# Finer weave of gate products with attention, and one VectorE instruction for banded attention's bias, scale and maximum

**Profile.** How to read it: one execution, slowest core, us unless ns; L and a number is a source line. 1 busy time by engine, 2 the same in 40 slices (tenths; PEclk the granted TensorE clock), 3 DMA queues, 4 the chain that set the end, 5 groups by cost and what they waited for, 6 DMA issues and landing times. The chain is left out here.

```text
span 4458.9 us, 47186 instructions
## 1 busy us (share of the span) xinstructions
PE 3814.0 (86%) x17646; PEld 2817.5 (63%) x17646; DVE 2082.0 (47%) x3305; ACT 1443.4 (32%) x2501; POOL 73.3 (2%) x62
## 2 busy tenths in 40 slices
PE   6997978899887899769899886999699877898777
PEld 2886977566556688448566565888585535685435
DVE  1766665655443544236555444444433354333263
ACT  2554332243432222132244433222223333223332
POOL 0000000100000000000100000000000010000010
PEclk9998989999998899879999997999797589896688
DMA  7443542211112233443111112222131001230001
GB/s 287 135 128 118 163 149 94 61 58 57 38 48 90 71 94 94 175 162 99 62 52 57 33 61 72 88 92 94 59 93 47 10 10 33 71 95 19 15 5 57
DMA packets 95513, 362.04 MB, mean 81 GB/s; under 512 B 10976, under 2 KB 11232, under 8 KB 93792
## 3 DMA queue, kind: packets, MB, share of 16 engines
q1 hardware_dynamic: 95328, 359.52, 24.8%
HBM read 352.13 MB, written 7.34 MB: 81 GB/s over the span
## 5 line engine op out<-in xcount | busy, mean ns | idle before, releaser
L374 PE MATMUL banks<-h_hi,w_hi 128*128 128x512 f32 (+1 forms) x2808 | 1038.5, 370 | 117.3 <-PEq L571 39.5
L360 DVE TENSOR_TENSOR w_lo<-w_raw,w_hi 128x1024 fp32r<-128x1024 f32 x543 | 664.3, 1224 | 880.7 <-ACT w_hi L352 880.1
L375 PE MATMUL banks<-h_lo,w_hi 128*128 128x512 f32 (+1 forms) x2808 | 1025.9, 365 | 0.0
L376 PE MATMUL banks<-h_hi,w_lo 128*128 128x512 f32 (+1 forms) x2808 | 1025.2, 365 | 0.0
L352 ACT ACTIVATE w_hi<-w_raw 128x1024 fp32r<-128x1024 f32 x543 | 572.0, 1055 | 470.4 <-DMA w_raw<-in_stream 434.3
L374 PEld LDWEIGHTS banks<-h_hi,w_hi 128*128 128x128 f32 x2808 | 537.3, 191 | 224.5 <-issue 125.9
L376 PEld LDWEIGHTS banks<-h_hi,w_lo 128*128 128x128 f32 x2808 | 535.7, 191 | 93.6
L375 PEld LDWEIGHTS banks<-h_lo,w_hi 128*128 128x128 f32 x2808 | 537.5, 191 | 90.6
L374 PE MATMUL banks<-mid_hi,w_hi 128*128 128x512 f32 (+1 forms) x768 | 276.3, 360 | 9.1 <-DVE mid_lo L881 9.1
L375 PE MATMUL banks<-mid_lo,w_hi 128*128 128x512 f32 (+1 forms) x768 | 275.7, 359 | 0.0
L376 PE MATMUL banks<-mid_hi,w_lo 128*128 128x512 f32 (+1 forms) x768 | 275.7, 359 | 0.0
(11 more groups left out here) (275 smaller groups left out, 4901.1 us busy)
## 6 DMA issues: line engine op xcount, KB each, us to landing
w_raw<-in_stream SPq DMA_DIRECT2D x591, 512.0 KB, 3.6
w_whole<-in_stream SPq DMA_DIRECT2D x48, 512.0 KB, 8.9
x_kept<-x SPq DMA_DIRECT2D x2, 2048.0 KB, 7.1
dft_table<-in_dft SPq DMA_DIRECT2D x2, 2048.0 KB, 7.8
x<-x_kept SPq DMA_DIRECT2D x2, 2048.0 KB, 8.6
x<-in_x SPq DMA_DIRECT2D x1, 2048.0 KB, 11.9
out_x<-x SPq DMA_DIRECT2D x1, 2048.0 KB, 6.2
context<-in_ctx SPq DMA_DIRECT2D x1, 1024.0 KB, 4.8
```

The costliest lines, as they stand in the source:

```text
L360: self.nc.vector.tensor_tensor(self.lo[:, c], self.raw[:, c], self.hi[:, c].bitcast(F32), ALU.subtract)\
L374: self.nc.tensor.matmul(out, w_hi, x_hi, start=start, stop=False)
L375: self.nc.tensor.matmul(out, w_hi, x_lo, start=False, stop=False)
L376: mm = self.nc.tensor.matmul(out, w_lo, x_hi, start=False, stop=stop)
```

**Timings so far.**

- measured time, median of three: 4461.71 us
- the profiled execution's own time, and its span: 4460.67 us, 4458.9 us
- TensorE busy (matmul): 3814.0 us, 86%
- VectorE, ScalarE busy: 2082.0 us (47%), 1443.4 us (32%)
- one gate product: starts of L374 next to each other at full rate: 2503.72 and 2504.43 us
- maximum of a latent step (L1074), one of its two exponentials (L1058): 1.76 us, 0.90 us
- starts of L1085 in two steps of the two-map attention next to each other: 2313.38 and 2320.32 us
- transposes (L1028) waiting for ScalarE's copy (L1049), latent stage of the second layer: 29.7 us in 29 waits

**Reference program.**

```python
def _token_mixer(h, ...):                       # first layers
    u_f, dq, gq, u_c, gate_logits = split(h @ w_in)
    o_d = diff_attention(dq, dk, dv, lam)       # 4 heads, 2 maps each: p0 - lam * p1
    o_g = gqa_attention(gq, gk, gv)             # 8 query heads, 2 key heads
    o_d = rms_norm(o_d, subln) * (1 - lam_init)
    y_f, y_c = fourier_mix(u_f), conformer_conv(u_c, ...)
    g_f, g_d, g_g, g_c = split(sigmoid(gate_logits), 4)
    merged = (g_f * (y_f @ w_br_fourier) + g_d * (o_d @ w_br_diff)
              + g_g * (o_g @ w_br_gqa) + g_c * (y_c @ w_br_conv))
    return merged @ w_out

def swa_mixer(q, k, v, ...):                    # hybrid layers, 8 heads, band of 128
    sc = q @ k.T * 64 ** -0.5 - slope * dist    # two key blocks for each query block
    sc = where(valid, sc, -1e30)
    p = softmax(concat([sc, sink]))[..., :-1]
    return p @ v
```

**Modification.** Three things are changed. First, the gate parts: the first 18 attention steps now run beside the Fourier branch alone; the convolution branch, the differential branch and the first three logit tiles of the GQA branch run beside the other steps, and gate tiles are woven in pieces of two products. Second, the norm behind differential attention broadcasts its row factors in the matmul's operand and not by a copy on VectorE. Third, banded attention's bias is no longer added on TensorE: one VectorE instruction reads scores and bias, adds, scales, takes the maximum together with the sink, and writes the sum to a ring of three SBUF tiles that the exponential reads; a score bank is free after it. The constants of the hybrid layers are loaded later, in the load that brought the bias table before.

```diff
-GATE_PARTS = [gate_part((0, 3), 1), gate_part((1,), 4), gate_part((2,), 1)]
+LAST = gate_part((2,), 3)
+GATE_PARTS = [gate_part((0,), 2), gate_part((3,), 2) + gate_part((1,), 4) + LAST[:3], LAST[3:]]
+GQA_SLOT = (7, 4, 5, 6)
...
 def weave(*threads):
-    at = []
-    for n, (_, costs) in enumerate(threads):
-        total, done = sum(costs), 0.0
-        for c in costs:
-            at.append(((done + c / 2) / total, n))
-            done += c
+    at = [(mark, n) for n, (_, marks) in enumerate(threads) for mark in marks]
     for _, n in sorted(at):
         next(threads[n][0])
+
+def even_marks(n):
+    return [(i + 0.5) / n for i in range(n)]
...
 class Gates:
-    def costs(self, part):
-        return [8.0 if t[0] == "logit" else float(BRANCH_K[t[2]]) for t in GATE_PARTS[part]]
+    def pieces(self, tile):
+        count = KD if tile[0] == "logit" else BRANCH_K[tile[2]]
+        return [range(k, min(k + 2, count)) for k in range(0, count, 2)]
+
+    def marks(self, tiles):
+        pe, side, at = [], [], 0
+        for tile in tiles:
+            side.append(at)
+            for ks in self.pieces(tile):
+                pe.append(at + len(ks) / 2)
+                at += len(ks)
+            side.append(at)
+        return [m / at for m in pe], [m / at for m in side]
...
 # attention's ScalarE thread, at the end of a GQA group
                         act.wait_ge(self.multiplied.sem, self.multiplied.at(g + 1))
+                        self.y_free(act, g)
                         nc.scalar.activation(self.y_hi(g), K.ps[:, 5, 0:self.NT], ACT.Copy).then_inc(self.out_hi.sem, 1)
...
 class SubNorm:   # TensorE
-            pe.wait_ge(self.wide.sem, self.wide.at(n + 1))
...
-                mm = nc.tensor.transpose(K.ps[:, 5, i * P:(i + 1) * P], self.spread[:, i], K.const("ident"))
+                c = n * nt + i
+                mm = nc.tensor.matmul(K.ps[:, 5, i * P:(i + 1) * P], self.rs[:, c:c + 1].to_broadcast([P, P]),
+                                      K.const("ident"), start=True, stop=True)
...
 def attend_and_merge_stage(...):
-        c1 = gates.costs(1)
-        cut = max(4, len(c1) * (sub_end - sub_at) // (end - sub_at))
+        conv_end = gates.tiles.index(("proj", KD - 1, 3))
+        att.y_free = lambda act, g: gates.wait_tile(act, conv_end) if g > n_diff else None
+        part = GATE_PARTS[1]
+        cut = len(part) * (sub_end - sub_at) // (end - sub_at)
...
-            weave(*zip((attend, gates.pe(pe, 0)), early_parts))
-            weave(*zip((attend, gate, sub.pe(pe)), middle))
-            weave(*zip((attend, gate), late))
+            weave((attend, early_at), (gates.pe(pe, 0), first_pe))
+            weave((attend, middle_at), (gate, middle_pe), (sub.pe(pe), sub.marks()))
+            weave((attend, late_at), (gate, late_pe))
...
 def attention_stage(...):   # TensorE
-                    pe.wait_ge(exped.sem, exped.at(m - bufs + 1))
+                    free = row_max if biased else exped
+                    pe.wait_ge(free.sem, free.at(m - bufs + 1))
...
-                    adds = h.bias(i) if h.bias is not None else []
-                    mm = nc.tensor.matmul(scores_at(m, lo, hi), q[:, i * P:(i + 1) * P], src,
-                                          start=True, stop=not adds)
-                    for n, (b0, b1, add) in enumerate(adds):
-                        mm = nc.tensor.matmul(scores_at(m, b0, b1), K.const("ident"), add,
-                                              start=False, stop=n == len(adds) - 1)
+                    mm = nc.tensor.matmul(scores_at(m, lo, hi), q[:, i * P:(i + 1) * P], src, start=True, stop=h.mask is None)
+                    if h.mask is not None:
+                        mm = nc.tensor.matmul(scores_at(m, i * P, (i + 1) * P), K.const("ident"), h.mask(i), start=False, stop=True)
...
 # VectorE
-                    nc.vector.reduce_max(mx[:, c], scores_at(m, c0, c1), AX_X).then_inc(row_max.sem, 1)
+                    if biased:
+                        if m >= 3:
+                            dve.wait_ge(exped.sem, exped.at(m - 2))
+                        nc.vector.tensor_tensor_reduce(
+                            out=with_bias[:, m % 3, c0:c1], in0=scores_at(m, c0, c1), in1=h.bias(i), scale=h.scale,
+                            scalar=h.sink, op0=ALU.add, op1=ALU.max, accum_out=mx[:, c])\
+                            .then_inc(row_max.sem, 1)
+                    else:
+                        nc.vector.reduce_max(mx[:, c], scores_at(m, c0, c1), AX_X).then_inc(row_max.sem, 1)
                     dve.wait_ge(row_max.sem, row_max.at(m + 1))
-                    if sinks:
-                        nc.vector.scalar_tensor_tensor(out=mx[:, c], in0=mx[:, c], scalar=h.scale, in1=h.sink,
-                                                       op0=ALU.mult, op1=ALU.max).then_inc(dve_step.sem, 1)
-                        steps[0] += 1
-                        dve.wait_ge(dve_step.sem, dve_step.at(steps[0]))
```

More of the change, by code:

```diff
@@ L174, in const_parts @@
     parts["rot"] = rot
+    n = np.arange(64)
+    ang = 2 * np.pi * (np.outer(n, n) % 64) / 64
+    cs = np.zeros((P, 2 * P))
+    for g in range(2):
+        cs[64 * g:64 * g + 64, 64 * g:64 * g + 64] = np.cos(ang) / 8
+        cs[64 * g:64 * g + 64, P + 64 * g:P + 64 * g + 64] = np.sin(ang) / 8
+    parts["dft64"] = cs
     rot2 = np.zeros((P, P))
@@ L186, in const_parts @@
         parts[f"dup{g}"] = dup
[L187 to L193, removed]
     q = np.arange(P)
@@ L233 @@
     CONST_N += _part.shape[1]
+N_EARLY = CONST_AT["rot_mla"][0]
 VEC1 = dict(b_mod=48, g_pre_mix=8, g_post_mix=8, g_pre_mlp=8, g_post_mlp=8, q_norm=1, k_norm=1,
@@ L447, in const @@
         at, n = CONST_AT[name]
-        return self.consts[:, at:at + n]
+        if at < N_EARLY:
+            return self.consts[:, at:at + n]
+        return self.late_consts[:, at - N_EARLY:at - N_EARLY + n]
     def count_of(self, name):
@@ L932, in __init__ @@
         self.y_hi, self.y_lo = y_hi, y_lo
-        self.normed = None
+        self.normed = self.y_free = None
         self.nq, self.nk, self.n_keys = NT // P, n_keys // P, n_keys
@@ L963, in __init__, with marks @@
         self.flat = K.ps[:, 0:2 * self.wide // BANK, :].rearrange("p b n -> p (b n)")
-    def costs(self, first, last):
-        return [1.0] * (self.MICRO * (last - first))
+    def marks(self, first, last):
+        return even_marks(self.MICRO * (last - first))
     def scores_at(self, lane, a, b):
@@ L1163, in pe @@
             count = KD if kind == "logit" else BRANCH_K[n]
[L1164 to L1175, removed]
+            for ks in self.pieces(tile):
+                for k in ks:
+                    if kind == "logit":
+                        hi, lo = self.h_hi[:, k, 0:NT], self.h_lo[:, k, 0:NT]
+                    else:
+                        if f == 0:
+                            ready = self.y[n].ready(k)
+                            pe.wait_ge(ready[0], ready[1])
+                        hi, lo = self.y[n].hi(k), self.y[n].lo(k)
+                    mm = W.multiply(pe, K.ps[:, 6 + t % 2, 0:NT], self.ends.first[t] + k, hi, lo, k == 0, k == count - 1)
+                if ks[-1] == count - 1 and not self.ends.by_chunk[t]:
+                    mm.then_inc(self.tile_done.sem, 1)
+                yield
     def last_block(self, part):
@@ L1250, with __init__ @@
 class SubNorm:
-    def __init__(self, K, scope, tiles, gain, squares, spread, hi, lo, NT, after):
-        self.sq, self.spread = squares, spread
+    def __init__(self, K, scope, tiles, gain, squares, hi, lo, NT, after):
+        self.sq = squares
         self.K, self.tiles, self.gain, self.hi, self.lo, self.NT, self.after = K, tiles, gain, hi, lo, NT, after
         S = K.count_of
-        self.squared, self.summed, self.root, self.inverse, self.wide, self.scaled, self.out_hi, self.out_lo = (
-            S("sub_squared"), S("sub_summed"), S("sub_root"), S("sub_inverse"), S("sub_wide"), S("sub_scaled"),
+        self.squared, self.summed, self.root, self.inverse, self.scaled, self.out_hi, self.out_lo = (
+            S("sub_squared"), S("sub_summed"), S("sub_root"), S("sub_inverse"), S("sub_scaled"),
             S("sub_hi"), S("sub_lo"))
@@ L1264, in __init__, with marks @@
         self.rs = K.sb(scope, "sub_rstd", [n * self.nt])
-    def costs(self):
-        return [1.0, 1.0] + [1.0] * len(self.tiles)
+    def marks(self):
+        return even_marks(2 + len(self.tiles))
     def pe(self, pe):
@@ L1281, in pe @@
         for n in range(len(self.tiles)):
-            pe.wait_ge(self.wide.sem, self.wide.at(n + 1))
-            if n > 0:
+            if n == 0:
+                pe.wait_ge(self.inverse.sem, self.inverse.at(1))
+            else:
                 pe.wait_ge(self.scaled.sem, self.scaled.at(n))
             for i in range(nt):
-                mm = nc.tensor.transpose(K.ps[:, 5, i * P:(i + 1) * P], self.spread[:, i], K.const("ident"))
+                c = n * nt + i
```

(88 more changed lines are left out.)

**Forecast.** TensorE was taken to set the pace in banded attention and to idle 41 of 448 us in a latent merge; 62 us banded plus 47 us merges, 109 us together, gave 4355 us, range 4322 to 4398.

**After the run.** Faster: a run takes 2.7% less time than it did.

The changed kernel takes 4339.43 us, the median of four runs (4336.71 to 4343.85), for 4460.81 us before: a ratio of 0.9728 with a 95% interval of 0.9711 to 0.9745, 121 us less. The forecast was 4355 us with 4322 to 4398. The profiled execution after took 4343.85 us, with a span of 4342.1 us.

The account below looks back on a forecast made before the run.

Parts of the forecast that it names:

- 62 us for banded attention: Both banded attention stages: the bias matmul, 68.3 us busy on TensorE, disappears; less remaining waits at each head's end, 62 us saved.
- 44 us for the two latent merges: Merge stages of two latent layers: moving gate products from the first 18 steps behind gives 426 for 448, 22 us each.
- 3 us for the context merge: Short context stage: a few us saved, within 47 us for all merges.
- the 168 us that VectorE's maximum waits: Banded attention: VectorE's maximum waits 168 us in all, always for the matmul that adds the bias.
- VectorE's load: Banded attention: a 0.44 us two-operand reduction replaces the maximum, the sink instruction goes; load hardly moves, far below TensorE's.
- 126 us for the first 18 steps: Latent merge, first stretch: 116 us of TensorE work remains, but a chain of about 7 us a step makes about 126.
- 230 us for the other steps: Latent merge, second and third stretches: 146 + 62 + 17 = 225 us of work without starving, say 230.
- 70 us for the last branch: Latent merge, last stretch: 17 us lighter, takes 70 us.
- The other side: First 18 steps keep 10 us each, 33 us lost per latent layer, half the banded gain: about 4495 us; slower 0.03.

**Why the prediction was right, and where it was not.**

**The main cause.** The change saved 121 us, 4339.4 us for 4460.8. Two causes carry it. The bias matmul of banded attention is gone from TensorE: with that part of the change alone the kernel took 4406.0 us for 4459.5, 53.5 us less. And gate products (TensorE's work for the gated merge) are woven with attention in pieces of two instead of whole tiles: with everything else as after, whole tiles took 4418.6 us, 79 us more; with the old distribution of the gate parts over the attention steps pieces of two took 4347.3 and whole tiles 4420.2 us, 73 us more. The new distribution alone is worth 8 us with pieces of two; the 2 us with whole tiles are less than the runs of one kernel differ. The rest of the weave cost 14 us as long as tiles were whole. In sequence, from the 4459.5 us: -53.5, +14.3, -72.9, -7.9, together -120 us.

**The number: nearer than its terms.** The prediction took off 62 us for banded attention, 44 us for the two latent merges and 3 us for the context merge. The traces have 54.4 and 74.9 us off and 5.9 us on. The latent term was 31 us too small and the two others 8 and 9 us too large, so it is partly luck that the sum of 109 us came so near to 121. (Taken from 4461.7 us it gives 4353 us; the 4355 us stated is a slip.) The reason given for the latent term, more products in the later steps and fewer in the first, was worth 2 us with whole tiles. What paid, the small pieces, had no term of its own; without them the changed kernel took 4418.6 us, slower than the range allowed.

**Banded attention: mechanism right, term too large.** The prediction said that TensorE sets the pace there and that nearly all of the bias matmul's 68.3 us would come off, less what waits at each head's end: 62 us. It was 54.4 us. TensorE did set the pace: the kernel before without the bias matmul, and with VectorE's old instructions, took 4406.2 us, as much as with the new instruction. The step that failed is the use of a group's busy time as what TensorE would be relieved of. Matmuls overlap their neighbours in the records: one bias matmul of the kernel before starts at 3441.68 us, 0.07 us before its scores end, and ends 0.21 us after the next transposes have begun. Over both stages TensorE's busy time fell by 58.3 us, not 68.3. Another 3.9 us came back as idle time, because a head's transposes still wait for its last weights (11.3 us of such waits in the first stage before, 13.9 us after). 58.3 - 3.9 = 54.4 us. The prediction also misread one row: the 168 us that VectorE's maximum waits are not all waits for the bias. In the banded stages it was 117.5 us; the others lie in the causal attention stages, where the same line of the kernel adds a mask and where that matmul stays.

**VectorE's load: right.** The new instruction takes 0.483 us for 128x256 and 0.083 us to read its accumulator, where the maximum took 0.424 and the sink's join 0.160 us; VectorE's busy time in the first stage went from 46.9 to 43.6 us. (The prediction's 0.44 us for the maximum is a mean over four shapes.) The Trainium skill, in "VectorE: DVE Perf Modes", section "Rules for kernel authors", says of chained operations not to fuse for speed but to "Minimize op *count*, not sems". The trace agrees that fusing brought VectorE itself little: 3.3 us in a stage of 32 blocks, with 200 recorded instructions before and after, as the read of the accumulator is recorded by itself. The 54 us are TensorE's.

**Latent merges: right direction, about 60% of the size, and for another reason.** The prediction gave 22 us for each of the two latent stages; they gained 38.0 and 36.9 us. It had 126 us for the first 18 steps, 230 us for the other steps and 70 us for the last branch. In the second layer these were 138.5, 202.0 and 71.1 us.

- *The first 18 steps* took 7.7 us each instead of 7. The estimate also subtracted the moved products from 178 us of TensorE work, but its stretch ended 8 us before step 18; cut at step 18, that work was 185 us.
- *The other steps* are the step that failed. The prediction added TensorE's busy time before (146 us) and the moved products (79 us) as if the first were fixed. It was not: TensorE's busy time there was 141 us in the bounds of the steps, at granted clocks of 0.87 and 0.93. After the change it is 200.9 us including 336 matmuls more (78 us at 0.232 us each, their pace from start to start), so the old work takes 123 us, 18 us less, at clocks of 0.96 and 1.00. An estimate from the granted clock: (1 - 0.87) x 51.9 + (1 - 0.93) x 117.9 = 15.0 us were lost to it before, and (1 - 0.96) x 45.9 = 1.8 us after. So some 13 of the 18 us are the clock's; the others were not singled out. Over the whole second latent stage the granted clock was 0.96 and 0.97 with whole tiles, 0.98 with pieces of four and 0.98 and 0.99 with pieces of two. Where idle time went, the clock rose with it, and the gain was paid twice.
- *What removed the idle time* was mainly not the order, as the prediction's sum over steps with more and fewer products had it, but the small pieces. Transposes of attention weights share one PSUM bank, and each set waits for ScalarE's copy of the set before, 0.7 to 1.6 us near the end of attention in the kernel before. A piece of two products (1.4 us) between two sets hides that; a tile of eight hides one of several and holds up the scores behind it. VectorE's maximum waited 50.4 us for its scores in the second latent stage with whole tiles, 33.3 with pieces of four and 23.1 with pieces of two.
- *How the waits add up.* The transposes' waits for copies in the second latent stage are 24.5 us with whole tiles, 15.3 with pieces of four and 5.5 with pieces of two, at stage lengths of 458.1, 434.3 and 417.0 us. From whole tiles to pieces of two, the waits for copies, exponentials and weights together shrink by 27.6 us (39.6 to 12.0) and TensorE's busy time, at a clock of 0.99 for 0.96, by 14.3 us; that covers the 41.1 us of the difference. The copies alone do not: with the old distribution they are 34.6 us in whole tiles at the same length (457.8 us), and 15.3 us in pieces of two at 424.8 us. The three kinds together do follow the lengths roughly: 36.3 and 39.6 us with whole tiles (old and new distribution), 24.9 with pieces of four, 15.5 and 12.0 with pieces of two.

The Trainium skill, in "Perfetto Trace Analysis", section "Optimization Strategy", says that where the most contended engine changes over time, time may be won by interleaving those regimes. No run here leaves the interleaving out, so its own worth is not shown; both kernels interleave the same two regimes, and the size of the pieces alone was worth 73 to 79 us.

**The context merge: wrong.** The prediction took a few microseconds off; the stage took 182.9 us for 177.0. TensorE hardly waited for copies there before, so there was nothing for small pieces to hide. With the old gate parts the stage took 179.1 us in pieces of two and with the new ones 182.9 to 184.3 us in any size, so the new order costs some 4 us there. Of the 5.9 us, 2.9 are TensorE's busy time (163.4 us for 160.5) and 3.0 are idle: TensorE waited 3.3 us for exponentials and 3.2 for gates, where it had been 1.6 and 0.8.

**The other side.** The feared case, first steps that keep their 10 us while later ones grow, did not come: the first steps fell to 7.7 us, and the later ones had 1.1 us of idle time left. Nor did the new VectorE instruction cost half the banded gain, as 54.4 of the 62 us came.

**What to carry to other kernels.**

When two streams of work share an engine in a fixed order, cut the filler to the length of the wait it is to fill: here a filler of 1.4 us beside waits of 0.7 to 1.6 us. Pieces of one product were not tried. Move work between stretches only after that; with coarse pieces the move was worth 2 us, with fine ones 8. Expect less from the removal of a group of matmuls than its busy time where the records overlap, here 58.3 us for 68.3. And in a stretch below full granted clock the work that stays may get faster once idle time is filled, as it did in the merges (0.87 and 0.93 before, 0.96 and 1.00 after); in banded attention, where idle time grew, it did not.

**What the runs showed of the hardware.**

TensorE's mean granted clock was 0.51 to 0.54 (0.5 is the 1.2 GHz level, 1 the 2.4 GHz one) in both banded stages, before and after, although the profile has it busy 84 to 90% of them. In the first stage of the kernel before it was 1.00 from 3411.2 to 3412.7 us, after 11 us in which TensorE had been busy 6.8 us, and 0.50 from 3420 to 3440 us, of which TensorE was busy 17.7. What a float32 matmul costs at either level can be read from the timeline, at the stage's start and just after 3440 us (from 3440 to 3445 us the granted clock was 0.50):

```profile
3412.04 0.70 PE L1563 MATMUL banks<-swa_keys,swa_q 64*128 64x256 f32 x2
...
3412.67 0.70 PE L1566 MATMUL banks<-alibi,consts 128*128 128x256 f32 x2
...
3440.53 1.22 PE L1563 MATMUL banks<-swa_keys,swa_q 64*128 64x256 f32 x2
...
3441.68 1.22 PE L1566 MATMUL banks<-alibi,consts 128*128 128x256 f32 x2
```

The bias of one block starts 0.63 us after its scores in the first case and 1.15 us in the second. Scores and bias were thus each nearly twice as dear in most of this stage as at full clock, and removing the bias matmul did not bring the clock back (0.53 and 0.52 after).
